# High and low weights side by side on the same stationary activation tile, in the token-major products of a decoder layer

**Profile.** How to read it: one execution, slowest core, us unless ns; L and a number is a source line. 1 busy time by engine, 2 the same in 40 slices (tenths; PEclk the granted TensorE clock), 3 DMA queues, 4 the chain that set the end, 5 groups by cost and what they waited for, 6 DMA issues and landing times.

```text
span 1770.8 us, 25679 instructions
## 1 busy us (share of the span) xinstructions
PE 1761.6 (99%) x8984; PEld 1485.5 (84%) x8984; DVE 1085.4 (61%) x1281; ACT 860.8 (49%) x952; POOL 229.8 (13%) x347
## 2 busy tenths in 40 slices
PE   9999999999999999999999999999999999999998
PEld 7888988889888888888888888888888888888887
DVE  7698897978867545455565444444455555545566
ACT  6765464555555444444445444444444434444455
POOL 5035070441620000000010000000000000000011
PEclk9999999999999999999999999999999999999999
DMA  7556465464656565655555555555555555555663
GB/s 273 172 190 187 147 199 177 139 219 134 195 173 227 190 193 189 196 188 195 183 185 190 188 189 188 187 188 189 189 190 188 189 190 190 192 189 189 193 211 132
DMA packets 103984, 332.52 MB, mean 188 GB/s; under 512 B 23200, under 2 KB 23600, under 8 KB 103664
## 3 DMA queue, kind: packets, MB, share of 16 engines
q1 hardware_dynamic: 88448, 320.12, 55.8%
q10 hardware_dynamic: 14384, 5.52, 1.3%
q0 software_dynamic: 1088, 6.03, 1.0%
HBM read 328.46 MB, written 3.16 MB: 187 GB/s over the span
## 4 chain that ended last, share of the span: by engine, by line
PE 99%; ACT 1%; issue 0%; DVE 0%; DVEq 0%; POOL 0%; ACTq 0%; POOLq 0%
PE acc L334 49%; PE acc L339 25%; PE acc L313 11%; PE acc L318 6%; PE ps L910 1%; PE acc L922 0%; PE acc L921 0%; PE acc L920 0%; PE ps L689 0%; PE ps L679 0%; PE ps L889 0%; PE ps L644 0%; PE ps L742 0%; PE ps L735 0%; ACT whi L298 0%; PE ps L334 0%
## 5 line engine op out<-in xcount | busy, mean ns | idle before, releaser
L306 DVE TENSOR_TENSOR wlo<-raw,whi 128x1024 fp32r<-128x1024 f32 x604 | 761.5, 1265 | 627.7 <-ACT whi L298 613.7
L298 ACT ACTIVATE whi<-raw 128x1024 fp32r<-128x1024 f32 x603 | 636.5, 1059 | 748.5 <-PE acc L339 637.4
L334 PE MATMUL acc<-whi,ax 128*128 128x512 f32 x2496 | 620.1, 390 | 0.1
L334 PEld LDWEIGHTS acc<-whi,ax 128*128 128x128 f32 x2496 | 466.3, 188 | 97.9 <-issue 1.8
L339 PE MATMUL acc<-wlo,ax 128*128 128x512 f32 x1248 | 333.7, 389 | 0.0
L339 PEld LDWEIGHTS acc<-wlo,ax 128*128 128x128 f32 x1248 | 234.2, 188 | 49.0 <-DVE wlo L306 0.2
L313 PE MATMUL acc<-ax,whi 128*128 128x512 f32 x896 | 228.7, 397 | 0.1
L313 PEld LDWEIGHTS acc<-ax,whi 128*128 128x128 f32 x896 | 160.9, 189 | 30.4 <-ACTq L1204 0.3
L334 PE MATMUL acc<-whi,fx 128*128 128x512 f32 x704 | 174.3, 390 | 0.0
L579 POOL TENSOR_TENSOR sqsum<-sqsum,t 128x512 f32<-128x512 f32 x16 | 27.6, 1727 | 1108.6 <-ACT t L1340 1108.0
L334 PEld LDWEIGHTS acc<-whi,fx 128*128 128x128 f32 x704 | 131.8, 188 | 27.2
(11 more groups left out here) (275 smaller groups left out, 1170.4 us busy)
## 6 DMA issues: line engine op xcount, KB each, us to landing
raw<-in_win SPq DMA_DIRECT2D x223, 512.0 KB, 3.7
raw<-in_wgu SPq DMA_DIRECT2D x176, 512.0 KB, 3.5
raw<-in_wd SPq DMA_DIRECT2D x88, 512.0 KB, 3.5
raw<-in_wb SPq DMA_DIRECT2D x32, 512.0 KB, 3.5
raw<-in_wo SPq DMA_DIRECT2D x32, 512.0 KB, 3.4
raw<-in_wpg SPq DMA_DIRECT2D x32, 512.0 KB, 4.2
raw<-in_wa SPq DMA_DIRECT2D x16, 512.0 KB, 4.3
blk_m<-inv_in ACTq DMA_DIRECT2D x16, 128.0 KB, 3.5
```

Source lines behind the costliest of these rows:

```text
L298: nc.scalar.activation(whi[:, s], raw[:, s], ACT.Copy).then_inc(hi_done, 1)
L306: nc.vector.tensor_tensor(wlo[:, s], raw[:, s], whi[:, s].bitcast(F32), ALU.subtract).then_inc(lo_done, 1)
L334: nc.tensor.matmul(into[buf][:, m], x[:, WIDE_K * h + kt, q, m * P:(m + 1) * P], whi_w[:, s, kt], start=first and kt == 0 and q == 0, stop ...
```

**Starting point.**

| | before |
|---|---|
| median of three runs | 1773.23 us |
| profiled execution | 1772.46 us |
| its span | 1770.8 us |
| PE (matmul) busy | 1761.6 us, 99% |
| PEld (weight load) busy | 1485.5 us, 84% |
| DVE busy | 1085.4 us, 61% |
| ACT busy | 860.8 us, 49% |
| granted clock of TensorE | 0.999 |

**Computes.**

```
h      = rms_norm(x) @ w_in             -> u, v, q, k, v', z, beta, a, gate logits
y_a    = gelu(u) * (causal 128x128 mixing of rms_norm(gelu(v)))
y_b    = rms_norm(gated_delta_rule(conv+silu of q, k, v')) * silu(z)
x      = x + (gate_a * (y_a @ w_branch_a) + gate_b * (y_b @ w_branch_b)) @ w_out
x      = x + (silu(f_gate) * f_up) @ w_down,   f = rms_norm(x) @ w_gate_up
x      = x + sigmoid(rms_norm(x) @ w_ple_gate) * (p @ w_ple_proj)
out    = rms_norm(x)
```

**Modification.** In halves with tokens on the partitions, the 12 products are written in another order: for each of the four stationary activation tiles, low x high weights, high x high weights, high x low weights. Since low weights are now used from the third matmul on, both waits (`hi_done`, `lo_done`) stand ahead of the first. The very first half of the program keeps the old order. The number of matmuls, their operands and the place of `half_used` are as before, and no other engine's instructions are touched.

```diff
         if rows:
             at_start = phase == "v" and n == 0
             pe.wait_ge(first_hi if at_start else hi_done, half_of(phase, i, n) + 1)
-            for kt in range(WIDE_K):
-                if at_start and kt == 1:
-                    pe.wait_ge(hi_done, 1)
-                for m in range(TILES):
-                    for q in range(2):
-                        nc.tensor.matmul(into[buf][:, m], x[:, WIDE_K * h + kt, q, m * P:(m + 1) * P], whi_w[:, s, kt],
-                                         start=first and kt == 0 and q == 0, stop=False, skip_group_check=True)
-            pe.wait_ge(lo_done, half_of(phase, i, n) + 1)
-            for kt in range(WIDE_K):
-                for m in range(TILES):
-                    mm = nc.tensor.matmul(into[buf][:, m], x[:, WIDE_K * h + kt, 0, m * P:(m + 1) * P], wlo_w[:, s, kt],
-                                          start=False, stop=last and kt == WIDE_K - 1, skip_group_check=True)
+            if not at_start:
+                pe.wait_ge(lo_done, half_of(phase, i, n) + 1)
+
+            def product(kt, m, q, w, begin=False, end=False):
+                return nc.tensor.matmul(into[buf][:, m], x[:, WIDE_K * h + kt, q, m * P:(m + 1) * P], w[:, s, kt], start=begin, stop=end,
+                                        skip_group_check=True)
+
+            if at_start:
...
+            else:
+                for kt in range(WIDE_K):
+                    for m in range(TILES):
+                        product(kt, m, 1, whi_w, begin=first and kt == 0)
+                        product(kt, m, 0, whi_w)
+                        mm = product(kt, m, 0, wlo_w, end=last and kt == WIDE_K - 1)
```

More of the change, by code:

```diff
@@ L328, in use_half @@
             pe.wait_ge(first_hi if at_start else hi_done, half_of(phase, i, n) + 1)
-            for kt in range(WIDE_K):
-                if at_start and kt == 1:
-                    pe.wait_ge(hi_done, 1)
-                for m in range(TILES):
-                    for q in range(2):
-                        nc.tensor.matmul(into[buf][:, m], x[:, WIDE_K * h + kt, q, m * P:(m + 1) * P], whi_w[:, s, kt],
-                                         start=first and kt == 0 and q == 0, stop=False, skip_group_check=True)
-            pe.wait_ge(lo_done, half_of(phase, i, n) + 1)
-            for kt in range(WIDE_K):
-                for m in range(TILES):
-                    mm = nc.tensor.matmul(into[buf][:, m], x[:, WIDE_K * h + kt, 0, m * P:(m + 1) * P], wlo_w[:, s, kt],
-                                          start=False, stop=last and kt == WIDE_K - 1, skip_group_check=True)
+            if not at_start:
[5 more added lines that the diff above has]
+                for kt in range(WIDE_K):
+                    if kt == 1:
+                        pe.wait_ge(hi_done, 1)
+                    for m in range(TILES):
+                        for q in range(2):
+                            product(kt, m, q, whi_w, begin=first and kt == 0 and q == 0)
+                pe.wait_ge(lo_done, 1 + half_of(phase, i, n))
+                for kt in range(WIDE_K):
+                    for m in range(TILES):
+                        mm = product(kt, m, 0, wlo_w)
+            else:
+                for kt in range(WIDE_K):
+                    for m in range(TILES):
+                        product(kt, m, 1, whi_w, begin=first and kt == 0)
+                        product(kt, m, 0, whi_w)
+                        mm = product(kt, m, 0, wlo_w, end=last and kt == WIDE_K - 1)
         else:
```

**Predicted.** TensorE was taken to set the time. New waits of 1.3 us at the start and 4.9 in the groups, with 0 for the product order, made 6.2 us: 1779 us forecast, 0.33% slower, range 1775 to 1783.

**Outcome.** New time over old: 1.0036, so close to no change.

The changed kernel takes 1779.4 us (median of 6 runs, 1778.82 to 1780.37), the kernel before beside it 1772.66 us (1772.00 to 1773.70). The ratio is 1.0036, with a 95% interval of 1.0026 to 1.0046: slower by 6.4 us by the ratio and 6.7 between the medians, where 6.2 us were forecast. The profiled execution has a span of 1777.1 us, 6.3 more than before.

A forecast was written before the change was run, and what follows sets the result against it.

The forecast's parts named there:

- The pace: Dense halves in w_gate_up and w_down: 12 matmuls still take 2.72 us, 226.7 ns each, despite the new product order.
- The step from `narrow` (256 columns) to 512 columns: Same-tile products at 256 columns step evenly at 120 ns, so the 1932 same-tile pairs at 512 columns were taken to save 0.
- B: Rival: at 512 columns a repeated tile skips 13.4 ns, saving 25.9 us over 1932 pairs, so 1753.5 us; chance 0.08.
- D: Rival: longer runs into one PSUM bank cost 1 ns per product, 5.8 us more, so 1785 us; chance 0.08.
- The steady part at 0: From the end of the four groups on, about 440 touched halves have their low part early: 0 lost.
- The start, 1.3 us: At the program's start, halves 1 to 7 wait for late low parts; delays don't add up, 1.3 us in all.
- The groups, 4.9 us: In delta-rule groups 1 to 3, half 28 starts 1.64, 1.68 and 1.61 us late; these add up to 4.9 us.
- Rigid VectorE: VectorE's work in the groups is shifted with PE's progress, so the three group delays add up to 4.9 us.
- rival C: VectorE may be ahead in groups 2 and 3, leaving the start and one group: 2.9 us, 1776 us; chance 0.17.
- What would show it: Load waits for VectorE's low part: some 1.5 us in each of three z blocks, about 1.2 at the start, 6 in all.
- the 13.4 ns per product: In w_gate_up, the part of each matmul's 226.7 ns beyond the 213.3 ns that streaming 512 columns takes at 2.4 GHz.

**Why the prediction was right.**

- **The pace.** 226.7 ns a product before and after; the runs with three products on one tile and with alternating banks leave it there too (each 2.72 us for 12). The step from `narrow` (256 columns) to 512 columns held. Rivals B and D are out.
- **The steady part at 0.** Right: no loss from 535 us on, and the run with the wait one half further shows that in w_gate_up all halves but one have room for 2.72 us more.
- **The start, 1.3 us.** 1.19 by half 7 in the traces; 1.4 in the run that keeps this term alone, whose trace has 1.2 at the start.
- **The groups, 4.9 us.** 6.19 - 1.19 = 5.0 us. Within a group the account was not quite mine: I charged all of it to half 28. Half 25, whose low part ends just as the half starts, has a short pause of its own, and each pause has a tail (below). In group 1 of the changed kernel:

```profile
237.32 1.36 DVE L306 TENSOR_TENSOR wlo<-raw,whi 128x1024 fp32r<-128x1024 f32 x1
```

```profile
238.83 0.69 PE L333 MATMUL acc<-whi,ax 128*128 128x512 f32 x2
```

  In a dense stretch this half would have followed the product at 238.40 at 238.63. Since I measured half 28 against its old start, the sum came out the same. That it did so to 0.1 us is partly luck: the wait took 0.14 us from the end of the low part and not 0.17, the start had shrunk to 1.1 us by group 1, and the tails of about 0.1 us behind half 28, which I had not counted, made up for it.
- **Rigid VectorE (against rival C).** Right: the late low part comes back in every group, at 246.97, 355.01 and 463.05 in the changed kernel. The two rows that answer to the earlier trace rows are:

```profile
355.01 1.38 DVE L306 TENSOR_TENSOR wlo<-raw,whi 128x1024 fp32r<-128x1024 f32 x1
```

```profile
463.05 1.36 DVE L306 TENSOR_TENSOR wlo<-raw,whi 128x1024 fp32r<-128x1024 f32 x1
```

  They are 2.79 and 4.52 us later than before, as VectorE's stretch of work hangs on PE and was shifted with it. So what PE lost in one group bought nothing in the next.
- **What would show it.** The four late starts are where I said. But the view of the loads' waits, which I named, has most of them under "issue", and that of PE has 1.14 to 1.25 us in the z blocks and not 1.5, 0.83 at the start and not 1.2, 4.4 in all and not 6, because modelled ends of matmuls hide part of a pause.
- **A loose reading.** I wrote that the other entries of the loads' waits before are as small as 0.2 us. They are not: they go up to 2.1 us (L644), and L334 has 1.8 under "issue". The large ones stand in the first 20 us and enter no term of the sum.

No run beats the kernel before. The nearest, with the old order at the late halves, equals it: the new order has nothing to give, and its wait can at best be made free.

**What to carry to other kernels.**

A wait costs only where its signal comes later than the instruction that has it, so an edit that moves a wait forward is priced by comparing, instance by instance, the end of the releasing work with the new place of the wait; the slack of a usual half (5.6 us in w_gate_up) says nothing of the four late ones. Where an engine is full, look for its old waits that were hidden only by work in front of them. Before reordering products for a shared operand, look in the trace for a place where the operand is shared already, and read the distance between the starts there.

**What the runs showed of the hardware that was not expected.**

- A pause of TensorE has a tail even at full clock. In the changed kernel half 28 of group 1 takes 2.85 us from its first product to the transposes, 0.13 more than a dense half, at a granted clock of 1.00 (behind the other three late starts it is 0.09 to 0.11):

```profile
248.40:251.30 2.90, 2.84 (x12) 2.31 (x13) 2.90 (x3) 2.90 (x4) 2.59 (x5) 1.00 0.56 169
```

- In the run with the wait one half further, pauses cost the clock in some places and not in others. After 2.55 us of standing it fell to 0.56 (245.40 to 249.30). In group 2 PE stood for 2.81 us before 356.56, and the next stretch had full clock:

```profile
356.56 0.73 PE L334 MATMUL acc<-whi,ax 128*128 128x512 f32 x2 [2.81 <-DVE wlo L306]
```

```profile
356.50:360.00 3.50, 3.44 (x15) 2.87 (x16) 3.35 (x6) 0.39 (x1) 3.11 (x6) 1.00 0.52 177
```

  The length of the pause alone doesn't tell the two apart, since the clock fell after 2.19 us too (before 555.46), and what does was not tried. The pauses of 1.2 us in the changed kernel left the clock alone. The Trainium skill (TensorE: Matmul & The Clock Gate, What's actually happening) says that the throttled state is the default and activity releases it; the 0.56 after a pause agrees.
- What the 13.4 ns per product are stays open. They are there at 256 columns as at 512 (120 ns against 106.7), on a new tile and on the same one, in one bank and in alternating banks, and always with a load for every product. But they are no fixed addition: in the slow stretch of the run with the wait one half further, three products pass from 246.27 to 247.55, 426.7 ns each, which is 512 columns at 1.2 GHz with nothing over.
